# Retention layer: a head's squares are added on VectorE, turned by four transposes and summed along the columns

## The diff under test

The squares of tile 0 go to the SBUF tile `dg`, those of tiles 1, 2 and 3 to the PSUM banks `sc1`, `sc0`, `sc1`. DVE adds the latter three to `dg` as they come (`r_ss1` to `r_ss3`). ACT's square of tile 3, which goes to the bank that held tile 1's, waits for `r_ss1`. The four groups of `columns` leave PE's list; where the last one stood, between unit 10 and unit 11, PE waits for `r_ss3` and turns `dg` by four transposes of 128 x 128 into bank `st`. DVE sums each of the four turned blocks along its columns, which gives a 128 x 4 tile, applies scale and epsilon as before, and goes on with the same eight steps of the root.

```diff
+        def turned_squares(e, x, bank, name):
+            for t in range(NT):
+                last = e.transpose(bank[:, t * P:(t + 1) * P], x[:, t * P:(t + 1) * P], ident)
+            last.then_inc(*PE.done(name))
@@ ACT
                 for n in range(4):
                     e.wait_ge(*PE.at(f"r_o{n}", i))
-                    if n >= 2:
-                        e.wait_ge(*PE.at(f"r_cols{n - 2}", i))
-                    e.activation(sq[:, n % 2, :], ob[n % 2][:, :], ACT.Square).then_inc(*AC.done(f"r_sq{n}"))
+                    if n == 3:
+                        e.wait_ge(*V.at("r_ss1", i))
+                    e.activation((dg if n == 0 else sc[n % 2])[:, :], ob[n % 2][:, :], ACT.Square)\
+                     .then_inc(*AC.done(f"r_sq{n}"))
@@ PE
                     last.then_inc(*PE.done(f"r_o{n}"))
-                    if n >= 1:
-                        e.wait_ge(*AC.at(f"r_sq{n - 1}", i))
-                        columns(e, sq[:, (n - 1) % 2, :], 0, "first" if n == 1 else False, False, f"r_cols{n - 1}")
                 e.wait_ge(*V.at("r_g0", i))
                 feat(e, acc[0], c + 10, U["ret"] + 10)
-                e.wait_ge(*AC.at("r_sq3", i))
-                columns(e, sq[:, 1, :], 0, False, "last", "r_cols3")
+                e.wait_ge(*V.at("r_ss3", i))
+                turned_squares(e, dg, st, "r_cols3")
@@ DVE
                 gate(1)
+                for n in range(1, 4):
+                    e.wait_ge(*AC.at(f"r_sq{n}", i))
+                    step(e, e.tensor_tensor(dg[:, :], dg[:, :], sc[n % 2][:, :], ALU.add), V, f"r_ss{n}")
                 e.wait_ge(*PE.at("r_cols3", i))
-                rsqrt(e, NT, 1.0 / RV, "r_root")
+                step(e, e.tensor_reduce(rs[:, 1, 0:NT], st[:, :].rearrange("p (t n) -> p t n", t=NT), AX.X, ALU.add), V)
+                step(e, e.tensor_scalar(rs[:, 1, 0:NT], rs[:, 1, 0:NT], 1.0 / RV, EPS, ALU.mult, ALU.add), V)
+                roots(e, 0, NT, "r_root")
                 gate(2)
```

## What the kernel has to compute

```
scores  = q k^T * decay            # per head, 512 x 512 tokens, lower block triangle
o       = scores v                 # 512 tokens x 512 columns
o       = o * rsqrt(mean over the 512 columns of o^2 + 1e-6) * gain
y       = o * silu(g)
out     = y @ w_out                # over all heads together
```

## Where the time went without the edit

| | |
|---|---|
| median of 3 runs | 1879.26 us (1878.15 to 1880.44) |
| the profiled execution, its time | 1887.83 us |
| its span | 1886.0 us |
| its mean granted PE clock | 0.982 |
| PE busy | 1836.2 us (97% of the span), 9504 instructions |
| PEld busy | 1526.0 us (81%) |
| DVE, ACT, POOL busy | 862.8, 462.0, 1107.1 us (46%, 24%, 59%) |

### Profiler output for the unedited kernel

The page is one execution under the profiler, slowest core; times in us unless marked ns, Lnnn a source line. Parts: engine busy times, 40 slices in busy tenths (PEclk is TensorE's granted clock), DMA queues, the critical chain, the costliest instruction groups (busy, mean ns, idle before and its releaser), DMA issues.

```text
span 1886.0 us, 26523 instructions
## 1 busy us (share of the span) xinstructions
PE 1836.2 (97%) x9504; PEld 1526.0 (81%) x9504; DVE 862.8 (46%) x1433; ACT 462.0 (24%) x938; POOL 1107.1 (59%) x848
## 2 busy tenths in 40 slices
PE   8999999999999999999999999989899899999998
PEld 4888888888888888888878778877878778888887
DVE  5733516165334323443342796785365473313311
ACT  3121211110222222222221226554332322101200
POOL 3746555589355444544457658964047397767863
PEclk9999999999899999999999999997999999999999
DMA  9423232275232223322223331200023143333331
GB/s 368 129 72 94 68 89 72 67 266 186 78 89 78 72 65 95 85 80 72 61 84 97 95 81 47 66 23 23 1 79 90 34 123 100 100 90 89 100 101 56
DMA packets 281585, 172.82 MB, mean 92 GB/s; under 512 B 6000, under 2 KB 272560, under 8 KB 280496
## 3 DMA queue, kind: packets, MB, share of 16 engines
q1 hardware_dynamic: 275024, 151.01, 27.1%
q10 hardware_dynamic: 6496, 20.93, 3.2%
HBM read 169.69 MB, written 2.10 MB: 91 GB/s over the span
## 4 chain that ended last, share of the span: by engine, by line
PE 88%; DVE 8%; ACT 2%; issue 1%; DMA 1%; POOL 0%; ACTq 0%; DVEq 0%; POOLq 0%
PE acc L386 13%; PE acc L388 13%; PE acc L387 13%; PE ob L386 4%; PE ob L388 4%; PE ob L387 4%; PE acc L434 4%; PE acc L435 3%; PE acc L436 3%; PE st L447 3%; PE acc L416 3%; PE acc L418 3%; PE acc L417 3%; DVE conv_out L2462 2%; PE sc L1513 2%; PE ob L1432 2%
## 5 line engine op out<-in xcount | busy, mean ns | idle before, releaser
L753 POOL TENSOR_TENSOR wl<-raw,wh 128x512 fp32r<-128x512 f32 x456 | 644.6, 1434 | 19.3
L750 POOL TENSOR_SCALAR wh<-raw 128x1024 fp32r<-128x1024 f32 (+1 forms) x232 | 267.2, 1152 | 633.3 <-PE acc L388 198.4
L386 PE MATMUL acc<-hh,wh 128*128 128x512 f32 x800 | 325.4, 407 | 1.2 <-ACT sq L1364 1.2
L388 PE MATMUL acc<-hh,wl 128*128 128x512 f32 x800 | 313.5, 392 | 0.0
L387 PE MATMUL acc<-hl,wh 128*128 128x512 f32 x800 | 312.9, 391 | 0.0
L386 PEld LDWEIGHTS acc<-hh,wh 128*128 128x128 f32 x800 | 151.2, 189 | 35.3 <-issue 2.6
L388 PEld LDWEIGHTS acc<-hh,wl 128*128 128x128 f32 x800 | 151.0, 189 | 33.1
L387 PEld LDWEIGHTS acc<-hl,wh 128*128 128x128 f32 x800 | 151.3, 189 | 32.3 <-issue 2.4
L434 PE MATMUL acc<-wh,hh 128*128 128x256 f32 x512 | 146.8, 287 | 0.5 <-POOL wl L753 0.5
L435 PE MATMUL acc<-wl,hh 128*128 128x256 f32 x512 | 144.8, 283 | 0.0
L436 PE MATMUL acc<-wh,hl 128*128 128x256 f32 x512 | 144.7, 283 | 0.0
(11 more groups left out here) (456 smaller groups left out, 3372.4 us busy)
## 6 DMA issues: line engine op xcount, KB each, us to landing
raw<-in_att_w_in SPq DMA_DIRECT2D x64, 512.0 KB, 3.9
raw<-in_mlp_w SPq DMA_DIRECT2D x64, 512.0 KB, 4.0
raw<-in_ret_w_in SPq DMA_DIRECT2D x48, 512.0 KB, 3.7
ada_w<-in_ada_w ACTq DMA_DIRECT2D x8, 1536.0 KB, 7.1
raw<-in_w_in SPq DMA_DIRECT2D x23, 512.0 KB, 3.6
ada_w<-in_ada_w SPq DMA_DIRECT2D x16, 512.0 KB, 10.0
raw<-in_ret_w_out SPq DMA_DIRECT2D x16, 512.0 KB, 3.9
raw<-in_att_w_out SPq DMA_DIRECT2D x16, 512.0 KB, 3.5
```

Source lines behind the costliest of these rows:

```text
L386: e.matmul(bank[:, :], wh[:, s, k, :], rhs_high(k), start=(start and k == 0), stop=False)
L388: last = e.matmul(bank[:, :], wl[:, s, k, :], rhs_high(k), start=False, stop=(stop and k == k1 - 1))
L750: e.tensor_scalar(wh[:, s, 0:k1, :], raw[:, s, 0:k1, :], 1.0, 1.0, ALU.mult, ALU.mult).then_inc(high_done, 1)
L753: low = e.tensor_tensor(wl[:, s, k0:k0 + KT // 2, :], raw[:, s, k0:k0 + KT // 2, :], wh[:, s, k0:k0 + KT // 2, :].bitcast(F32), ALU.subtract)
```

## Measured

Change in run time: -0.75%.

The changed kernel takes 1867.32 us (median of 7 runs, 1864.35 to 1871.44). The kernel before, timed beside it, takes 1882.82 us (7 runs, 1878.15 to 1886.77). The ratio is 0.9925 with a 95% interval of 0.991 to 0.994, so 14.1 us less (11.3 to 16.9). Forecast were 1866.9 us and a gain of 12.4 us.

A forecast was written before the change was run, and what follows sets the result against it. PE's own list was taken to bound the heads' stage. Savings of 1.79 + 0.85 + 0.46 = 3.10 us a head, 12.4 in all, took 1879.26 to 1866.9 us; range 1864.2 to 1870.0 us.

The forecast's parts named there:

- Groups 0 to 2: Sums among the output products and ahead of unit 10: leaving PE's list saves 1.79 plus 0.85 us a head.
- Group 3 against the transposes: Between units 10 and 11: four transposes at 0.35 us replace a group at 0.81, saving 0.46 us a head.
- ACT: Squares and copies of output tiles: squares into PSUM add nothing; the copy ahead of o3 has 0.87 us of cover.
- rival B: Output-tile copies or a transfer make PE wait 2.2 to 3.1 us a head, losing the gain; chance 0.04.
- DVE's additions: Three additions of about 0.69 us in DVE's idle time ahead of the transposes, with 4 us of cover.
- The root: DVE behind the transposes: root done 5.1 us after unit 10's end, 0.8 us of cover; the reduction costs nothing.
- rival A: The root comes late for the spread, losing 1 us a head, so 8.4 us are saved; chance 0.06.
- sixth part: What follows, including the gate freeing the next head's second bank, is tied to unit 11 and the spread, shifting with PE.
- rival C: Transposes let PE's clock fall at unit 11 in each head, 4.4 us lost in all; chance 0.03.

The follow-up runs named there:

- e5: The kernel before, with the groups of sums behind o1, o2 and o3 cut from four token blocks to two; 1876.1 us.
- e6: The kernel before, with the groups of sums behind o1, o2 and o3 issued twice, the second time into columns nothing reads; 1888.82 us.
- e1: The kernel after, with one group of eight one-column matmuls in place of the four transposes and DVE's reduction; 1871.25 us.
- e7: The kernel after, with the squares of tiles 1 to 3 in SBUF tiles instead of PSUM banks; 1865.31 us.
- e3: The kernel after, with three more DVE reductions behind the transposes, into columns nothing reads; 1866.42 us.
- e4: The kernel after, with six more DVE reductions behind the transposes, into columns nothing reads; 1895.05 us.

## Looking back

### Why the prediction was right

- **Groups 0 to 2 (1.79 + 0.85 us a head).** Measured from o0 to unit 10: 11.23 - 8.55 = 2.68 us against 2.64. The cost was read as a distance between starts, 0.81 to 0.895 us, and not as the 0.95 us that a group's own row is long. e5 and e6 show it to be in proportion to the number of matmuls.
- **Group 3 against the transposes (0.46 us).** Measured from unit 10 to the spread: 11.97 - 11.47 = 0.50 us; by e1 0.45. The row from the end of the program gave the price of transposes between two units, which the stage did not have.
- **ACT.** Square and copy of tile 1 end at 109.02; o3 could use the bank near 109.8. No wait for a copy is named (rival B). The squares into PSUM take 0.58 us, those into SBUF 0.60.
- **DVE's additions.** 0.69 us each and 3.9 us of cover, as forecast; e7 shows that their place does not matter.
- **The root.** Forecast 5.1 us behind the end of unit 10 with 0.8 us left; it is 122.76 - 117.52 = 5.24 us and 0.68 left. The way there was partly wrong: the integer step, which I had let run freely, was the first to stand behind POOL's split, and the multiplication was the second, so that six steps and not five came behind it. The sum came out since the split ends when it ends, which e3 shows. The price that I put on a late root (rival A), each us paid once a head, was too low for a long wait: e4 paid 6.0 to 7.1 us a turn for 4.26 us of waiting. And the deadline nearest to the root is the gate that follows it, by e3. The forecast's sixth part named the gate of the second bank alone and tied it to the spread; the gate of the first bank is tied to the root.
- **The clock (rival C).** Eight transposes a head leave the stage at 1.00, and the matmuls behind them are 0.23 us apart. The Trainium skill, page "TensorE: Matmul & The Clock Gate", section "Part 4: PE-mode transpose", has them not count as busy time in the same way; with 0.35 us of them at a time nothing of it is seen here. What did lower the clock was an idle PE, in e4.

The one size that was a little off is the sum: 3.10 us a head were forecast and 3.18 measured, 12.4 against 12.7 in all. That the time itself came within 0.5 us of the forecast is in part luck: the forecast counted from 1879.26 us, the median of three runs, and the median of the seven is 3.6 us higher. Counted from that, it would have been 1870.4 us.

### What to carry to other kernels

A sum over partitions by one-column matmuls costs PE by the number of its matmuls, here 0.09 to 0.11 us each; where several such sums end in one, add the operands on an idle vector engine first, and turn the total once. Before work is moved to another engine, find what it will be late for, the spread and also what stands behind it in the queue, and ask what already stalls there: a stall with a fixed end hides more work than the free time suggests (2.2 us of reductions in e3 moved the root by 0.39). A long wait of PE can cost more than its length: in e4, 4.26 us of waiting and the slow clock behind it.

### What the runs showed of the hardware

Small DVE steps of 128 x 4 values stand still for a whole pass of POOL (1.25 and 1.21 us instead of 0.17 in the kernel after). This held not only for steps with two SBUF inputs, as I had read from the rows before, but also for steps with one input, the integer step here and the scaling step in e3 (L2240, 0.51 us); and in e4 a step with two inputs stood for 1.01 us behind POOL's pass with one input (L756). The Trainium skill, page "SBUF — State Buffer", section "SBUF: two separate sides", says that VectorE and GpSimd share a pair of ports which one instruction holds for its whole length, and counts among the VectorE operations that need it those in a two-port mode besides those with two SBUF inputs. The durations agree: each blocked step ends within 0.1 us of the end of a pass of POOL. Whether the steps with one input run in such a mode no run shows. DVE's reductions from PSUM were not held up by the same passes: in e3 one took 0.69 us beside them.

An idle stretch of 4.26 us ahead of the spread brought the granted clock to 0.85 in it and 0.54 in the 6 us behind it, though PE had been at 1.00 up to it.
